# Key masks of 1024 in place of 512, and final outputs split between VectorE and ScalarE

**Profile.** How to read it: one execution, slowest core, us unless ns; L and a number is a source line. 1 busy time by engine, 2 the same in 40 slices (tenths; PEclk the granted TensorE clock), 3 DMA queues, 4 the chain that set the end, 5 groups by cost and what they waited for, 6 DMA issues and landing times.

```text
span 542.2 us, 9721 instructions; the slowest of 8 cores (538.5 to 542.2 us)
## 1 busy us (share of the span) xinstructions
PE 515.4 (95%) x3559; PEld 447.2 (82%) x3559; DVE 406.2 (75%) x1069; ACT 337.3 (62%) x652; POOL 82.3 (15%) x61
## 2 busy tenths in 40 slices
PE   6999899889989998999999999999999999999993
PEld 6999787566666666889998989999999999999991
DVE  2599968999999998973464545777777777777775
ACT  2575456869957779665578755565555656555553
POOL 1000043000000000190000001132322313133210
PEclk9999899999999999999899999999999999999998
DMA  8986023012111101000000306446556565555642
GB/s 229 322 263 189 1 77 117 1 40 79 40 39 40 40 1 40 1 1 1 0 2 5 114 5 200 144 140 224 161 189 194 176 205 168 192 168 188 199 146 78
DMA packets 18624, 59.92 MB, mean 111 GB/s; under 512 B 2832, under 2 KB 3856, under 8 KB 18448
## 3 DMA queue, kind: packets, MB, share of 16 engines
q1 hardware_dynamic: 18576, 59.30, 34.5%
HBM read 58.24 MB, written 1.05 MB: 109 GB/s over the span
## 4 chain that ended last, share of the span: by engine, by line
PE 58%; DVE 27%; issue 5%; ACT 4%; DMA 4%; SPq 1%; POOLq 0%; DVEq 0%; ACTq 0%
PE ps L620 10%; PE ps L621 10%; PE ps L622 10%; PE ps L1051 10%; DVE junk L1696 8%; PE ps L950 6%; DMA xraw<-in_x_keys 3%; PE ps L931 3%; PE ps L710 3%; DVE passed L1713 2%; DVE junk L1702 2%; DVE cnt L1766 1%; DVE xsqr L1515 1%; DMA wraw<-in_w_down 1%; PE ps L779 1%
## 5 line engine op out<-in xcount | busy, mean ns | idle before, releaser
L620 PE MATMUL ps<-h2H,wL 128*128 128x260 f32 x352 | 100.5, 285 | 0.0
L621 PE MATMUL ps<-h2L,wH 128*128 128x260 f32 x352 | 99.8, 283 | 0.0
L622 PE MATMUL ps<-h2H,wH 128*128 128x260 f32 x352 | 99.2, 282 | 0.0
L1094 ACT ACTIVATE wH<-wraw 128x1024 fp32r<-128x1024 f32 x74 | 77.1, 1052 | 16.1 <-PE ps L622 9.2
L575 POOL TENSOR_TENSOR wL<-wraw,wH 128x1024 fp32r<-128x1024 f32 x22 | 53.3, 2422 | 220.0 <-ACT wH L1094 220.0
L1484 DVE TENSOR_TENSOR wL<-wraw,wH 128x1024 fp32r<-128x1024 f32 x52 | 66.6, 1280 | 21.0 <-ACT wH L1094 21.0
L620 PEld LDWEIGHTS ps<-h2H,wL 128*128 128x128 f32 x352 | 66.2, 188 | 1.1 <-POOL wL L575 0.2
L621 PEld LDWEIGHTS ps<-h2L,wH 128*128 128x128 f32 x352 | 66.1, 188 | 0.8
L622 PEld LDWEIGHTS ps<-h2H,wH 128*128 128x128 f32 x352 | 66.4, 189 | 0.0
L822 PEld LDWEIGHTS ps<-junk,identB 128*128 128x128 bf16 x544 | 30.7, 97 | 25.1 <-DVE junk L1696 14.4
L822 PE MATMUL ps<-junk,identB 128*128 128x128 bf16 x544 | 45.9, 222 | 3.8 <-DVE junk L1696 3.5
(11 more groups left out here) (365 smaller groups left out, 1148.8 us busy)
## 6 DMA issues: line engine op xcount, KB each, us to landing
wraw<-in_w_up SPq DMA_DIRECT2D x44, 512.0 KB, 4.4
wraw<-in_w_down SPq DMA_DIRECT2D x22, 512.0 KB, 3.7
xraw<-in_x_keys SPq DMA_DIRECT2D x16, 512.0 KB, 10.4
wraw<-in_w_in SPq DMA_DIRECT2D x12, 512.0 KB, 3.4
wraw<-in_w_o SPq DMA_DIRECT2D x8, 512.0 KB, 3.6
xq<-in_xq SPq DMA_DIRECT2D x1, 1168.0 KB, 15.3
y<-yo SPq DMA_DIRECT2D x4, 256.0 KB, 2.1
wckR<-in_w_ck SPq DMA_DIRECT2D x2, 384.0 KB, 6.2
```

The costliest lines, as they stand in the source:

```text
L620: T.matmul(out, aL, bH, start=start, stop=False)
L621: T.matmul(out, aH, bL, start=False, stop=False)
L622: return T.matmul(out, aH, bH, start=False, stop=stop)
L1094: A.activation(part_hi(u), raw(u), ACT.Copy).then_inc(w_hi, 1)
```

**Old kernel.**

| | before |
|---|---|
| median of 3 runs | 543.2 us (543.06 to 553.57) |
| the profiled execution | 543.98 us, span 542.2 us |
| PE busy | 515.4 us, 95% |
| VectorE (DVE) busy | 406.2 us, 75% |
| ScalarE (ACT) busy | 337.3 us, 62% |
| search: masks of 512 keys in two stages | 22.1 us and 20.7 us |
| share of the chain of waits, PE / DVE | 58% / 27% |

**Reference program.**

```python
score = jnp.where(admissible[None], score, -jnp.inf)
vals, idx = lax.top_k(score, n_top)          # n_top = 256 of up to 2048 keys
...
x = x + conv_glu_ffn(rmsnorm(x, g_ffn[l]), w_up[l], conv_w[l], conv_b[l], w_down[l])
return rmsnorm(x, g_final)                   # y = x * rsqrt(mean(x*x) + EPS) * g_final
```

**Change tried.** The late tile's mask is made and counted in two pieces of 1024 keys, where it was four of 512; the number of products stays sixteen. At the end VectorE multiplies three of the four banks by the gain row before the factor is known, and ScalarE multiplies these by the factor in SBUF; the fourth bank is done as before. ScalarE's squares of the first tile go to a spare buffer, and its first root comes after the third square. Each bank's store waits for the engine that finishes it.

```diff
@@ -266,7 +266,9 @@
-        down_done, sq2_ready, y_ready = sem("down_done"), sem("sq2_ready"), sem("y_ready")
+        down_done, sq2_ready, y_gained = sem("down_done"), sem("sq2_ready"), sem("y_gained")
+        y_by_act, y_by_dve = sem("y_by_act"), sem("y_by_dve")
+        factor_made = sem("factor_made")
@@ -498,6 +500,10 @@
             return slice(part * 512, (part + 1) * 512)
 
         Y_PARTS = [(s, part) for s in range(2) for part in range(2)]
+        BY_ACT = [(0, 0), (0, 1), (1, 0)]
+
+        def output_ready(s, part):
+            return (y_by_act, BY_ACT.index((s, part)) + 1) if (s, part) in BY_ACT else (y_by_dve, 1)
 
         block = ctx.enter_context(nc.Block())
         SMALL = [(ident, a["ident"]), (pos, a["pos"])]
@@ -548,8 +554,8 @@
                     sp.wait_ge(x1_ready, 1)
                     sp.dma_start(halo_on[:], a["halo_on"].unsqueeze(0).to_broadcast([P, 2, SEG])).then_inc(on_loaded, 16)
             sp.dma_start(gain[:], a["g_final"].to_broadcast([P, DM])).then_inc(gain_loaded, 16)
-            for n, (s, part) in enumerate(Y_PARTS):
-                sp.wait_ge(y_ready, n + 1)
+            for s, part in Y_PARTS:
+                sp.wait_ge(*output_ready(s, part))
                 sp.dma_start(y[s][:, columns(part)], yo[:, s, columns(part)]).then_inc(y_stored, 16)
             sp.wait_ge(y_stored, 16 * len(Y_PARTS))
 
@@ -816,11 +822,11 @@
 
             def fold_tile(r):
 
-                for part in range(4):
-                    pe.wait_ge(tile_masked, 4 * r + part + 1)
-                    for i in range(4 * part, 4 * part + 4):
-                        ins = T.matmul(FOLDS[0], identB[:], junks[1].bitcast(BF16)[:, i * P:(i + 1) * P], start=(i == 0),
-                                       stop=(i == NT - 1))
+                for part in range(2):
+                    pe.wait_ge(tile_masked, 2 * r + part + 1)
+                    for i in range(KT):
+                        ins = T.matmul(FOLDS[0], identB[:], junks[1].bitcast(BF16)[:, (part * KT + i) * P:(part * KT + i + 1) * P],
+                                       start=(part == 0 and i == 0), stop=(part == 1 and i == KT - 1))
                 ins.then_inc(tile_folded, 1)
 
             def fold_halo(r):
@@ -1442,21 +1448,34 @@
                     used_unit(ffn_unit(i - 1, 2))
             A.activation(warm[:], ones[:, 0:1], ACT.Sqrt)
 
-            def final_square(s):
-
-                for part in range(2):
-                    act.wait_ge(down_done, 2 * s + part + 1)
-                    A.activation(yo[:, s, columns(part)], down(s, part), ACT.Square, scale=DM ** -0.5,
-                                 accum_out=final_sum[:, s, part:part + 1]).then_inc(sq2_ready, 1)
+            spare = acc[:].rearrange("p i h s n -> p (i h s n)")
+
+            def final_square(s, part):
+                act.wait_ge(down_done, 2 * s + part + 1)
+                into = yo[:, s] if s else spare
+                A.activation(into[:, columns(part)], down(s, part), ACT.Square, scale=DM ** -0.5,
+                             accum_out=final_sum[:, s, part:part + 1]).then_inc(sq2_ready, 1)
+
+            def output(s, part):
+                act.wait_ge(y_gained, 2 * s + part + 1)
+                act.wait_ge(factor_made, s + 1)
+                A.activation(yo[:, s, columns(part)], yo[:, s, columns(part)], ACT.Copy,
+                             scale=final_norm[1][:, s:s + 1]).then_inc(y_by_act, 1)
 
             def final_root(s):
                 v, factor, _ = final_norm
                 act.wait_ge(vn_ready, n_sqrt.up())
                 A.activation(factor[:, s:s + 1], v[:, s:s + 1], ACT.Sqrt).then_inc(sn_ready, 1)
 
-            for s in range(2):
-                final_square(s)
-                final_root(s)
+            final_square(0, 0)
+            final_square(0, 1)
+            final_square(1, 0)
+            final_root(0)
+            final_square(1, 1)
+            output(0, 0)
+            final_root(1)
+            output(0, 1)
+            output(1, 0)
 
         @block.vector
         def _(dve):
@@ -1692,7 +1711,7 @@
                     ins.then_inc(ql_lo, 1)
 
             def tile_mask(data, part, s1, s2, op0, op1):
-                keys = slice(part * QK, (part + 1) * QK)
+                keys = slice(part * KEYS[0], (part + 1) * KEYS[0])
                 V.tensor_scalar(junks[1].bitcast(BF16)[:, keys], data[:, keys], s1, s2, op0, op1).then_inc(tile_masked, 1)
 
             def halo_count(data, value, op):
@@ -2093,21 +2112,23 @@
 
             def final_factor(s):
                 dve.wait_ge(sn_ready, n_norm.up())
-                link(newton(factor[:, s:s + 1], t[:, s:s + 1], v[:, s:s + 1]))
-
-            def output(s, part):
-                V.scalar_tensor_tensor(yo[:, s, columns(part)], down(s, part), factor[:, s:s + 1], gain[:, columns(part)], ALU.mult,
-                                       ALU.mult).then_inc(y_ready, 1)
-
+                newton(factor[:, s:s + 1], t[:, s:s + 1], v[:, s:s + 1]).then_inc(factor_made, 1)
+
+            def gained(s, part):
+                dve.wait_ge(sq2_ready, 2 * s + part + 1)
+                V.tensor_tensor(yo[:, s, columns(part)], down(s, part), gain[:, columns(part)], ALU.mult).then_inc(y_gained, 1)
+
+            dve.wait_ge(gain_loaded, 16)
+            gained(0, 0)
             final_variance(0)
+            gained(0, 1)
             final_factor(0)
-            dve.wait_ge(gain_loaded, 16)
-            output(0, 0)
             final_variance(1)
-            output(0, 1)
+            gained(1, 0)
             final_factor(1)
-            output(1, 0)
-            output(1, 1)
+            dve.wait_ge(factor_made, 2)
+            V.scalar_tensor_tensor(yo[:, 1, columns(1)], down(1, 1), factor[:, 1:2], gain[:, columns(1)], ALU.mult,
+                                   ALU.mult).then_inc(y_by_dve, 1)
 
 
 def _feature_tiles(v):
```

**Outcome.** Change in run time: -1.4%.

| | before | after |
|---|---|---|
| median | 547.18 us (4 runs) | 536.19 us (535.28 to 536.84, 4 runs) |
| ratio, after to before | | 0.9855, 95% interval 0.9838 to 0.9872 |
| the profiled execution | 543.98 us, span 542.2 us | 536.11 us, span 534.3 us |
| mean span of the eight cores | 541.1 us | 532.8 us |
| PE busy | 515.4 us | 505.4 us |

The change is 1.45% faster, about 8 us, where 543.7 us and no real change had been forecast. Two of the four runs before took 551.16 and 553.57 us, so their median is 547.18 us and no longer 543.2 us; the ratio stands on runs that can be compared.

The account below looks back on a forecast made before the run. Bound by what each stage chains: VectorE in the search, TensorE's count close behind, and VectorE's norm and output work at the end. 543.2 + 1.5 (search) - 0.8 (end) = 543.9 us, stated as 543.7 us, range 540.5 to 546.5 us.

Parts of the forecast that it names:

- 1.5 us lost in the search: Threshold search: roughly 16 rounds without other VectorE work lose 0.11 us each, +1.8 us; 15 others gain about 0.02 us, -0.3 us.
- 0.8 us won at the end: End: second factor starts near 537.1 us instead of 537.29, only one 0.75 us output follows; ends 0.8 us earlier.
- the price of a key: Search masks: 0.267 us of 0.324 us is keys, 0.057 us fixed; two masks of 1024 take about 1.26 us, 0.12 less.
- what the reduction waited for: Search round: reduction starts 0.12 us after the fold, so a fold ending at 1.96 us puts it at 2.07, not 1.96.
- TensorE's longer last piece: Search fold: last piece grows from four products, 0.40 us, to eight, 0.64 us, counted only after its mask.
- The way to faster: Search: the reduction does not wait for the fold; 31 rounds save 0.12 us each, time about 538.9 us.
- the slow case: Search: the 0.057 us per mask grows with the keys; masks save nothing, every fold ends 0.24 us later, about 549 us.
- the stores keep their tail: End: output work ends 0.8 us earlier, while the stores' tail stays as it was.

**Why the prediction was wrong.**

Forecast were 543.7 us and no real change: 1.5 us lost in the search and 0.8 us won at the end. Measured were 536.19 us: 8.7 us won in the search and 0.1 to 0.3 us at the end.

**The main cause.** The kernel became faster because more than half of what a mask of 512 keys costs VectorE, about 0.19 of 0.324 us, is fixed: two masks of 1024 keys take 1.00 us, where four of 512 took 1.38 us. With the masks alone changed and the end left as it was, the kernel took 0.9877 of the time before (0.9823 to 0.9931), and the search, from its first to its last reduction, fell from 84.9 to 76.2 us, as much as with the whole change. With the end alone changed the ratio was 1.0018 (0.9978 to 1.0058) and the search stayed at 85.0 us.

**The step that failed: the price of a key.** A search round compares 2048 keys on VectorE, counts the result on TensorE and reduces the count on VectorE. The prediction split the 0.324 us from one mask of 512 keys to the next into 0.267 us for the keys and 0.057 us fixed. Masks of 512, 1024 and 2048 keys measured 0.407, 0.545 and 0.812 us: 0.13 to 0.14 us for 512 keys, so about 0.19 us of the 0.324 us was fixed. (A mask starts 0.08 us before the one ahead of it has ended, so of its own duration 0.27 us is fixed.) Two masks fewer give back 1.38 - 1.00 = 0.38 us of VectorE's time a round, not 0.12 us. The trace of the kernel before already held the slope, in another VectorE operation of the same kind (one 16-bit source, a 16-bit result, one value per partition where the mask has two), run at three sizes:

```profile
L1812 DVE TENSOR_SCALAR hi<-hi,upper x3: 236/486/745, 155.8 to 157.6; 128x1024 int16<-128x1024 int16 x1, 128x64 int16<-128x64 int16 x1, 128x2048 int16<-128x2048 int16 x1
```

In the timeline 64 elements took 236 ns, 1024 took 486 ns and 2048 took 745 ns; from 1024 to 2048 that is 0.13 us for each 512. The prediction had only looked at masks of one size, and one size can't give a slope.

The Trainium skill, in VectorE: DVE Perf Modes, section "The perf-mode tier table", puts `tensor_scalar` on bf16 data in SBUF at the fourfold rate and on fp32 at the twofold. The traces agree, with 16-bit integer keys and a bf16 mask: 512 and 1024 keys took 0.406 and 0.545 us from 16-bit data, but 0.420 and 0.690 us from the fp32 scores, so 512 more keys cost 0.14 us and 0.27 us. The prediction's 0.267 us for 512 keys is the price of fp32 data. The same page, in "The TRN2 errata", says that VectorE operations with a source in SBUF pay a fixed extra latency for each instruction, and that many small tiles pay it each time. The 0.27 us of fixed duration in the three mask sizes agrees with a fixed cost; no run here shows how much of it is that latency.

**The second step that failed: what the reduction waited for.** The prediction read the 0.12 us from the end of the fold to the reduction as TensorE's hand-off, and so charged any delay of the fold to the round. It was VectorE's own order of work. Where the reduction does wait for TensorE it starts 0.03 to 0.05 us behind the fold: 0.03 us in the changed kernel and in the kernel with one mask of 2048 keys, 0.05 us with four masks and two hand-offs. So the fold had about 0.08 us of slack before. That is why telling TensorE twice a round, with the masks unchanged, made a plain round 0.14 us longer where 0.24 us was expected.

**The step that held: TensorE's longer last piece.** The prediction let the fold end 0.06 + 0.64 = 0.70 us behind the last mask once eight products are left; it ends 127.77 - 127.08 = 0.69 us behind it, and in plain rounds the reduction does wait for it now. The plain rounds got 0.23 us of the 0.38 us, from 2.53 to 2.30 us, and the missing 0.14 us is that wait. The rounds in which VectorE also splits a latent query hide it and got 0.37 us: their reduction came 1.72 us into the round where it came 2.09 us in. The prediction had 0.11 us of loss and 0.02 us of gain for the two kinds, +1.5 us in sum. With 16 plain rounds and 15 of the others, 16 x 0.23 + 15 x 0.37 = 9.2 us; the 30 intervals between the reductions measured 8.7 us. Most of the rest is a wait that the prediction did not have: in the last round of the upper half VectorE needs the threshold of ScalarE's own search, and waits 0.54 us for it, where it did not wait before. One mask of 2048 keys shows the same limit from the far side: the mask was down to 0.81 us, yet all sixteen products, 1.07 us, stood behind it, VectorE idled 0.51 us in a plain round, and that round took 2.55 us. The signals to TensorE are not what costs: with half of them, four masks still took 1.38 us, and the kernel took 0.9998 of the time before (0.9955 to 1.0042).

**The way to faster that was named was another one.** It had 31 rounds save 0.12 us each if the fold were not waited for, 538.9 us. The time came out lower, at 536.19 us, although part of the wait for the fold is real, because the masks' saving was three times as large. On the price of a mask the only doubt was that even less of it were fixed, so that the saving would be nothing; the opposite was measured. Smaller slips changed nothing: 543.2 us less 31 x 0.12 us and less the 0.8 us of the end is 538.7 us, the slow case comes to about 548 us and not 549 us if the rounds with a latent query keep their 0.13 us of slack, and the durations of a single mask (0.407 us) and a single product (0.22 us) stand in the trace but not in the rows that were named for them.

**The end: 0.8 us forecast, 0.1 to 0.3 us there.** The forecast put the second factor 4.01 us behind ScalarE's first square and VectorE's last output 0.8 us earlier, and both held: the factor starts 3.99 us behind the square (4.20 us before), and the output ends 5.71 us behind it (6.57 us before). But the kernel ends when the last two banks are stored, and their transfers follow one another in one burst, 0.7 us each. Before, the third bank was ready 0.66 us ahead of the fourth, about as long as its transfer takes, so the fourth was hardly held up; from the third bank's readiness to the end of the burst it took 2.4 us (539.0 to 541.4 us). Now both are ready at once, because ScalarE scales the third bank only when the second factor is there, and the fourth stands behind the third: 2.4 us again (530.9 to 533.3 us). What counts is when the third bank is ready, and that moved only from 5.91 to 5.74 us behind the first square. With the third bank's store left out, the time from the first square to the end fell from 8.98 to 8.15 us on average. The prediction's sentence that the stores keep their tail is the step that failed here: from the last output to the end of the span it was 2.5 us before (539.66 to 542.2 us) and 3.4 us after (530.9 to 534.3 us).

The Trainium skill, in DMA: Bandwidth & Descriptors, section "Anatomy of one DMA — SWDGE (gpsimd) path", gives a transfer on GpSimd's path a fixed part of about 2.0 us and a part that grows with the bytes. The stores here are issued by SyncE, and the traces have the same shape: 2.4 us from the last output to the end with one bank in the last burst (532.2 to 534.6 us), 3.4 us with two that are ready together.

**What stays open.** The stretch from the last reduction to the first square took 329.0 us before, 329.9 us after and 328.7 us with the masks alone, as means of the cores. Between 250 and 270 us core 3 of the changed kernel had a mean granted clock of 0.86 of full speed, where core 3 of the kernel before had 1.00 at the matching place (258 to 278 us) and core 5 of the kernel before had 0.92:

```profile
250.00:270.00 20.00, 20.00 (x125) 17.97 (x125) 8.54 (x31) 11.12 (x27) 0.00 (x0) 0.86 0.01 1
```

In this row of the view by stretches, of core 3 of the changed kernel, the number behind the engines' busy times, 0.86, is the granted clock. It differs from core to core in both kernels, and nothing here shows that the change has a part in it. The end's own share is read from traces alone, since no ratio resolved it.

**What to carry to other kernels.**

Before a size is halved or doubled, take the cost of the same operation, with the same data types, at two sizes from the trace; the difference is the price of the data and the rest is paid for each instruction. On a chain of dependent rounds between two engines, fewer and larger pieces win until the consumer's share behind the last piece becomes what is waited for: here two pieces gave 2.30 us a plain round, four 2.53 us and one 2.55 us. A shorter round can also let a third engine fall behind: VectorE came to wait 0.54 us for ScalarE's own search once. At the end of a kernel, work back from the transfers: an output that is ready earlier is worth nothing while the transfer ahead of it is not yet through.

**What the runs showed of the hardware that was not expected.**

- A VectorE comparison with two values per partition on 16-bit keys took 0.407, 0.545 and 0.812 us for 512, 1024 and 2048 keys, about 0.27 us fixed and 3.8 keys per ns in each partition beyond that.
- The hand-back from TensorE's last product to VectorE's reduction is 0.03 to 0.05 us by the modelled ends of the products. A gap of 0.12 us was therefore not a hand-off.
- Two stores of 256 KB that become ready together moved at about 385 GB/s, one behind the other, and made the tail 0.83 us longer than a single one.
- The first bytes of such a store moved some 0.8 us after the data was ready: 539.00 to 539.8 us before, 530.9 to 531.7 us after, 532.2 to 533.0 us without the third bank's store.
